# Sums of squares as two rounded products, with the rounding on ScalarE and the remainder on GpSimd

## Chip, cores and metric

One Trainium2 chip, one core. The metric is the device time of one execution of the whole program in microseconds; lower is better. TensorE multiplies, VectorE and ScalarE work on tiles in SBUF and PSUM, GpSimd works on SBUF, SyncE issues most DMAs. The engines run side by side, each in the order of its own program, and wait for each other by semaphores.

## What is computed

A decoder layer with two branches over 1024 tokens: branch A is a gated linear recurrence (4 heads of width 128), branch B is differential attention (4 heads). Both end, head by head, in an RMS norm over the head's 128 channels:

```python
def rms_norm(x, gain):
    xf = x.astype(jnp.float32)
    xf = xf * lax.rsqrt(jnp.mean(xf * xf, axis=-1, keepdims=True) + RMS_EPS)
    return (xf * gain.astype(jnp.float32)).astype(x.dtype)

proj = h @ w_in[l]                       # 1024 x 1024 times 1024 x 6144
o_a = hgrn2_chunked(q, k_in, i, log_f)   # recurrence, per head
o_a = rms_norm(o_a, hg_norm_gain) * silu(hg)
o_b = diff_attention(dq, dk, dv, lam)    # two softmaxes, per head
o_b = rms_norm(o_b, diff_norm_gain) * (1.0 - lam_init) * silu(dg)
y = sigmoid(ma) * (o_a @ w_branch_a) + sigmoid(mb) * (o_b @ w_branch_b)
x = x + gate * rms_norm(y @ w_out, g_post)
```

All data is float32.

## The kernel before

The input projection is done by a seven-product scheme (Winograd's form of Strassen's): the weights come in 24 groups, and each group takes seven products of 512x512 blocks, M1, M2, M6, M5, M7, M3, M4 in this order. A product is done in three rounded parts: each operand is split into a rounded part ("hi", type fp32r, which TensorE multiplies in one pass) and a remainder ("lo"), and hi x hi, lo x hi and hi x lo are added up in a PSUM bank (lines 959 to 961). For four blocks of 128 rows that makes twelve matmuls per product.

For the weights, ScalarE writes the rounded part (`weight_high`, line 1225, a Copy into type fp32r) and GpSimd the remainder (`low`, line 647, a subtraction). GpSimd also makes the sums of weight blocks that the scheme needs (`combine`, line 628): one ahead of a group (`first_sum`), three in M6, one in M3. `weights(g, m)` holds GpSimd's work for one product. The ring of split weights has three places, so GpSimd starts on a product's weights when the product three before it has ended. `weight_high` for M6, M5, M7 and M3 waits until the sum that it rounds has been made; for M3 that is the fifth sum of the group.

Everything else is woven into the projection by hand. Time is counted in half steps: a half step is one half of a product (six matmuls), and 56 of them (28 products) are the round of one head. Tables give, for each piece of work, the half step of its head's round at which an engine comes to it. `units(m)` lists TensorE's pieces ahead of half step m: scores `qk`, transposes `tr` of the probabilities, `pv`, transposes `vt`, `dvt` and `kt`, levels `lev` and `st` and `o` of the recurrence, and the sums of squares `ssa` and `ssb`. ScalarE and VectorE loop over the same half steps; a piece that ScalarE or VectorE does for half step m comes in its queue after the work of half step m-1. At every even half step ScalarE first does `event` (evicts the product before) and then `weight_high` for the product two ahead. Pieces of branch A use the PSUM bank `by` and the transposes of branch B the bank `bx`; each unit waits until the one before it in its bank has been evicted.

The recurrence of head h runs in round h and up to half step 20 of the next; the attention of head h runs in round h+1. So at the end of a round the attention of one head ends while the recurrence of the next comes to its last pieces: `kt` at half steps 50 and 51, `st` at 53 and 54, `o` at 56 and 57.

The norms go like this, for each head in two halves of 512 tokens. VectorE clips the output (`clip_a` from `oa` into `k`, half steps 58 and 59; `clip_b` from `ob` into `sig` or the front of `p1`, 30 and 46). ScalarE squares in place (lines 1351 and 1358). TensorE multiplies by a 128x128 matrix of ones, which adds up over the channels and spreads the sum over all partitions (lines 840 and 843). ScalarE evicts with the scale and the epsilon, VectorE takes a reciprocal (`over`, lines 1744 and 1745), ScalarE a root, and VectorE multiplies (`finish`, lines 1758 and 1759) and reports by `s_oah` or `s_obh`. The eviction of the projection into the second half of `gate_b` (the M4 event at half step 56 of a round, line 1165) waits for `s_obh` of both halves.

Around the recurrence's sums, at half step 60, ScalarE also does the Exps of the first row of scores (`exps`, lines 1232 and 1240), and the scores of the second row (`qk`, line 774, half step 63) wait until these have read the bank `sp`.

Of the kernel before, what the change touches and what calls it, by code (L numbers as in the profile page):

```python
# [18 lines left out]
HALF = 512  # L19
# [90 lines left out]
TR_AT = [(8, 9), (13, 14), (18, 19), (23, 24), (28,), (33,), (37,), (41,)]  # L110
PV_AT = [11, 16, 21, 26, 30, 35, 39, 43]
DVT_AT = (0, 3)
SSB_AT = (34, 50)
CLIPB_AT, SQB_AT, OVERB_AT, ROOTB_AT, FINB_AT = (30, 46), (31, 47), (42, 51), (45, 53), (47, 54)
GATEB_AT, MULB_AT = (10, 13), (11, 14)
F_AT = (10, 12)
F_SCALE_AT = (10, 15)
LEV_AT = [18, 23, 28, 32, 37, 41, 45, 48]
PAIR_AT = [s + 1 for s in LEV_AT[1:]]
VT_AT, KT_AT, ST_AT, O_AT, SSA_AT = (21, 26), (50, 51), (53, 54), (56, 57), (61, 63)  # L120
CLIPA_AT, SQA_AT, OVERA_AT, ROOTA_AT, FINA_AT = (58, 59), (59, 60), (63, 70), (73, 73), (75, 76)
GATEA_AT, MULA_AT = (25, 28), (26, 29)
GATEA_0, MULA_0 = (30, 33), (31, 34)
SUM_HIGH_AT = {16: M6, 20: M5, 24: M7, 28: M4}
SUM_LOW_AT = {17: M6, 21: M5, 26: M7, 30: M4}
EVICT_AT = {19: (2, 0), 23: (2, 1), 27: (3, 0), 29: (3, 1)}
# [2 lines left out]
GATE_SUM_AT = [4 * ROUND_SLOTS + e for e in (12, 13, 23, 24, 27, 30, 33, 38)]  # L129
GATE_AT = 4 * ROUND_SLOTS + 43  # L130
PIECES = [(0, 2), (2, 4), (4, 8)]


def units(m):
# [39 lines left out]
def row_no(h, i):  # L174

    return NT * h + NT - 1 - i
# [30 lines left out]
def build(nc, x, c, w_ada, b_ada, g_pre, g_post, w_in, lb_logits, hg_norm_gain, lambda_q1, lambda_k1,  # L207
          lambda_q2, lambda_k2, diff_norm_gain, w_branch_a, w_branch_b, w_out, out):
    ctx = ExitStack()
    with ctx:  # L210
# [4 lines left out]
        def block_at(name, at, n=1, dt=F32, shape=None):  # L215
            return nc.alloc_sbuf_tensor_at(name, shape or [P, int(n * 1024)], dt, offset=START + int(at * BLOCK))
# [36 lines left out]
        va_tok = block_at("va_tok", 46)  # L253
        p0 = [block_at(f"p0_{n}", 47 + n) for n in range(2)]
        p1 = block_at("p1", 49)
        at = block_at("at", 50)
        gate_b = block_at("gate_b", 51)
        oa = block_at("oa", 52)
# [75 lines left out]
        def sem(name):  # L334
            return ctx.enter_context(nc.semaphore(name))
# [50 lines left out]
        s_sqb = sem("s_sqb")  # L386
        s_clipa, s_clipb = sem("s_clipa"), sem("s_clipb")
        s_sqa = sem("s_sqa")
        s_rva, s_rvb = sem("s_rva"), sem("s_rvb")
        s_rta, s_rtb = sem("s_rta"), sem("s_rtb")  # L390
        s_oah = sem("s_oah")
# [211 lines left out]
        def _(pool):  # L603
# [52 lines left out]
            def first_sum(g):  # L656

                for e in (0, 2):
                    pool.wait_ge(s_wq[g % 2][e], 16 * (g // 2 + 1))
                combine(w_raw[g % 2][2], w_raw[g % 2][0], w_raw[g % 2][2], ALU.subtract)  # L660
# [30 lines left out]
            for v in range(8):  # L691
# [2 lines left out]
                pool.wait_ge(s_wq[j // 2][2 * (j % 2) + kh], 16)  # L694
                split(v, 0, w_raw[j // 2][2 * (j % 2) + kh])
            first_sum(2)
            for g in range(2, GROUPS):
                for m in range(PROD):
                    weights(g, m)
                if g + 1 < GROUPS:  # L700
                    first_sum(g + 1)
# [50 lines left out]
        def _(pe):  # L752
            def unit(u):
# [25 lines left out]
                if name == "tr":  # L779
                    i, half = divmod(n, 2)  # L780
                    pe.wait_ge(s_comb, row_no(h, i) + 1)
                    for kk in range(4 * half, min(i + 1, 4 * half + 4)):
                        last = pe.transpose(bx[:, (kk % 4) * P:(kk % 4 + 1) * P], p0[i % 2][:, kk * P:(kk + 1) * P],  # L783
                                            ident[:, :])
                elif name == "pv":
                    i = n
                    pe.wait_ge(s_xa, x_act(("tr", h, 2 * i + (i >= 4))) + 1)
                    for kk in range(i + 1):
                        last = pe.matmul(by[:, 0:P], va_tok[:, kk * P:(kk + 1) * P], at[:, kk * P:(kk + 1) * P],  # L789
                                         start=(kk == 0), stop=(kk == i))  # L790
                elif name in ("vt", "dvt"):
                    if name == "vt" and h == 0:
                        pe.wait_ge(s_pja, 5 + n)
                    else:
                        pe.wait_ge(s_pjd, dve_reads(at_product(h, 1 if name == "vt" else 2, M3 if n else M2)))
                    for kk in range(4):
                        cc = 4 * n + kk
                        last = pe.transpose(bx[:, kk * P:(kk + 1) * P], stage[:, cc * P:(cc + 1) * P], ident[:, :])
                elif name == "lev":
                    if n == 0:  # L800
                        pe.wait_ge(s_f, 2 * h + 2)
                        pe.wait_ge(s_pja, act_reads(at_product(h, 0, M4)))
                        if h:
                            pe.wait_ge(s_pjd, dve_reads(at_product(h, 0, M7)))
                    else:
                        pe.wait_ge(s_upd, 8 * h + n)
                    for cc in range(NT):
                        for z in range(2):
                            zs = slice(cc * P + 64 * z, cc * P + 64 * z + 64)
                            zp = slice(64 * z, 64 * z + 64)  # L810
                            if n == 0:
                                last = pe.matmul(by[zp, cc * 64:(cc + 1) * 64], k[:, zs], q[:, zs], start=True, stop=True)
                            elif n < 7:
                                qv = q[:, zs].rearrange("p (b s j) -> p b s j", s=2, j=LEVELS[n - 1])[:, :, 1, :]
                                last = pe.matmul(by[zp, cc * 32:(cc + 1) * 32], k[:, zs], qv, start=True, stop=True)  # L815
                            elif z == 0:
                                last = pe.matmul(by[zp, cc * 64:(cc + 1) * 64], k[:, zs],
                                                 q[:, cc * P + 64:(cc + 1) * P], start=True, stop=True)
                elif name == "kt":
                    pe.wait_ge(s_upd, 8 * h + 8)  # L820
                    for kk in range(4):
                        cc = 4 * n + kk
                        last = pe.transpose(by[:, kk * P:(kk + 1) * P], k[:, cc * P:(cc + 1) * P], ident[:, :])
                elif name == "st":
                    pe.wait_ge(s_ya, y_act(("kt", h, n)) + 1)
                    for cc in range(4 * n, min(4 * n + 4, NT - 1)):
                        cs = slice(cc * P, (cc + 1) * P)
                        last = pe.matmul(by[:, (cc % 4) * P:(cc % 4 + 1) * P], kt[:, cs], v_tok[:, cs], start=True, stop=True)
                elif name == "o":
                    pe.wait_ge(s_yd, y_dve(("st", h, 1)) + 1)  # L830
                    pe.wait_ge(s_upq, len(LEVELS) * (h + 1))
                    for cc in range(4 * n, 4 * n + 4):
                        cs = slice(cc * P, (cc + 1) * P)
                        dst = by[:, (cc % 4) * P:(cc % 4 + 1) * P]
                        last = pe.matmul(dst, v_tok[:, cs], sc[:, cs], start=True, stop=(cc == 0))
                        if cc > 0:
                            last = pe.matmul(dst, st[:, (cc - 1) * P:cc * P], q[:, cs], start=False, stop=True)
                elif name == "ssa":
                    pe.wait_ge(s_sqa, 2 * h + n + 1)
                    last = pe.matmul(by[:, :], ones[:, :], k[:, n * HALF:(n + 1) * HALF], start=True, stop=True)  # L840
                elif name == "ssb":
                    pe.wait_ge(s_sqb, 2 * h + n + 1)
                    last = pe.matmul(bx[:, :], ones[:, :], (sig, p1)[n][:, 0:HALF], start=True, stop=True)
                last.then_inc(s_unit[name], 1)


# [171 lines left out]
        def _(act):  # L1018
# [284 lines left out]
            for m in range(2 * PROD, SLOTS + 2):  # L1303
# [45 lines left out]
                for h, e in recurrence(m, SQA_AT):  # L1349
                    act.wait_ge(s_clipa, 2 * h + e + 1)  # L1350
                    act.activation(part(k, e), part(k, e), ACT.Square, scale=DOWN).then_inc(s_sqa, 1)
                for h, e in recurrence(m, ROOTA_AT):
                    act.wait_ge(s_rva, 2 * h + e + 1)
                    act.activation(part(rms, e), part(rms, e), ACT.Sqrt).then_inc(s_rta, 1)
                for h, e in attention(m, SQB_AT):
                    act.wait_ge(s_clipb, 2 * h + e + 1)
                    t = (sig, p1)[e][:, 0:HALF]
                    act.activation(t, t, ACT.Square, scale=DOWN).then_inc(s_sqb, 1)
                if m in SUM_HIGH_AT:
                    e = SUM_HIGH_AT[m]  # L1360
                    if e == M6:
                        act.wait_ge(s_t2, 4)
                    elif e == M5:
                        act.wait_ge(s_t1, 4)
                    elif e == M7:
                        act.wait_ge(s_t3, 1)
                    else:
                        act.wait_ge(s_t4, 1)
                    sum_high(e, b_raw[e])
# [627 lines left out]
```

## Time and profile before

| what | value |
|---|---|
| median of three runs | 878.23 us (877.15 to 878.45) |
| span of the profiled execution | 876.5 us |
| outside of that span, against the median | 1.7 us |
| TensorE matmul busy | 837.7 us |
| VectorE busy | 609.5 us |
| GpSimd busy | 476.7 us |
| ScalarE busy | 471.5 us |
| granted TensorE clock, mean | 0.993 of full speed |

The profile is of one execution. It gives the span from the first to the last instruction; a time of its own for that execution beyond the span is not given, and the median of the runs stands for it. In the rows further down, PE is TensorE, DVE VectorE, ACT ScalarE and POOL GpSimd; matmuls are pipelined, so starts of neighbours tell more than the length of one.

### The profile page before, as it was taken

The numbers are of one execution on the slowest core, as the hardware profiler recorded it, in microseconds if no ns is written. First come the engines' busy times: TensorE is split into PE (matmuls) and PEld (weight loads), VectorE is DVE, ScalarE is ACT, GpSimd is POOL, SyncE is SP. The second block draws the span as 40 slices with busy tenths as digits, with TensorE's granted clock in tenths as the row PEclk, the third lists the DMA queues.
The fourth block names the chain that finished last, engine by engine and source line by source line (L and its number), as shares of the span: only waits on it lengthen the run. The fifth ranks groups of instructions, "written<-read, shape, count | busy, mean of one in ns | idle before, by whom it ended". The sixth has DMA issues, their size and how long they took to land. (4 is left out here: it accounts for less than half of the span.)

```text
span 876.5 us, 13099 instructions
## 1 busy us (share of the span) xinstructions
PE 837.7 (96%) x4781; PEld 661.6 (75%) x4781; DVE 609.5 (70%) x712; ACT 471.5 (54%) x861; POOL 476.7 (54%) x363
## 2 busy tenths in 40 slices
PE   2799899999999999999999999999999999999997
PEld 2578687777877777876777777778788888887885
DVE  3888863798694897776887857996401265697775
ACT  7677333876345776436855437754454641333452
POOL 6053665455564545563454654666778712236884
PEclk9999999999999999999999999999999999999999
DMA  9912011102110120120121013151211561202222
GB/s 322 353 39 61 1 49 49 49 1 73 49 49 25 49 70 4 49 73 17 32 73 34 17 49 121 51 166 49 73 48 54 208 207 48 85 25 97 97 96 96
DMA packets 75586, 68.11 MB, mean 78 GB/s; under 512 B 3652, under 2 KB 65156, under 8 KB 75524
## 3 DMA queue, kind: packets, MB, share of 16 engines
q1 hardware_dynamic: 75408, 67.25, 23.9%
q8 instruction: 39, 0.64, 0.3%
q14 instruction: 23, 0.19, 0.1%
q10 hardware_dynamic: 116, 0.03, 0.0%
HBM read 58.88 MB, written 8.39 MB: 77 GB/s over the span
## 5 line engine op out<-in xcount | busy, mean ns | idle before, releaser
L647 POOL TENSOR_TENSOR w_lo<-w_raw,w_hi 128x512 fp32r<-128x512 f32 x140 | 189.8, 1357 | 250.1 <-ACT w_hi L1225 249.1
L959 PE MATMUL pj<-b_hi,w_hi 128*128 128x512 f32 x712 | 298.9, 420 | 2.2 <-issue 1.3
L961 PE MATMUL pj<-b_hi,w_lo 128*128 128x512 f32 x712 | 279.6, 393 | 0.0
L960 PE MATMUL pj<-b_lo,w_hi 128*128 128x512 f32 x712 | 278.7, 391 | 0.0
L959 PEld LDWEIGHTS pj<-b_hi,w_hi 128*128 128x128 f32 x712 | 134.2, 189 | 43.7 <-issue 12.5
L961 PEld LDWEIGHTS pj<-b_hi,w_lo 128*128 128x128 f32 x712 | 134.0, 188 | 29.8
L960 PEld LDWEIGHTS pj<-b_lo,w_hi 128*128 128x128 f32 x712 | 134.6, 189 | 25.8 <-issue 3.1
L1225 ACT ACTIVATE w_hi<-w_raw 128x512 fp32r<-128x512 f32 x132 | 82.8, 627 | 54.8 <-PE pj L961 50.4
L628 POOL TENSOR_TENSOR w_raw<-w_raw,w_raw 128x512 f32<-128x512 f32 x66 | 94.6, 1433 | 3.5 <-DMA w_raw<-in_w_in 0.6
L708 POOL TENSOR_TENSOR wb_lo<-wb_raw,wb_hi 128x512 fp32r<-128x512 f32 x16 | 22.7, 1420 | 63.3 <-ACT wb_hi L1295 63.3
L1240 ACT ACTIVATE p<-sp,cols 128x1024 f32<-128x1024 f32 (+7 forms) x64 | 46.9, 738 | 0.8
L1632 DVE TENSOR_TENSOR y_all<-pj,snap_a 128x512 f32<-128x512 f32 x8 | 5.5, 692 | 58.4 <-PE pj L961 58.4
L725 POOL TENSOR_TENSOR w_lo<-y_all,w_hi 128x512 fp32r<-128x512 f32 x24 | 37.6, 1587 | 15.0 <-ACT w_hi L1396 14.7
L1671 DVE TENSOR_REDUCE cols<-sp 128x2 f32<-128x2048 f32 (+7 forms) x32 | 43.5, 1358 | 1.1
L1251 ACT ACTIVATE at<-bx 128x512 f32<-128x512 f32 (+3 forms) x48 | 23.3, 485 | 37.5 <-PE bx L783 37.5
L1702 DVE COPY_PREDICATED sc<-mask,by 64x256 f32<-64x256 int32 x48 | 25.9, 541 | 23.9 <-PE by L815 20.1
L1670 DVE TENSOR_TENSOR sp<-sp,causal 128x256 f32<-128x256 f32 x32 | 13.7, 430 | 41.2 <-PE sp L774 41.1
L789 PEld LDWEIGHTS by<-at,va_tok 128*128 128x128 f32 x288 | 36.6, 191 | 5.1 <-issue 3.0
L774 PE MATMUL sp<-dk,dq 64*128 64x512 f32 (+3 forms) x192 | 39.6, 517 | 0.4
L789 PE MATMUL by<-at,va_tok 128*128 128x128 f32 x288 | 37.6, 276 | 1.4 <-ACT at L1251 1.4
L1295 ACT ACTIVATE wb_hi<-wb_raw 128x512 fp32r<-128x512 f32 x16 | 10.1, 631 | 51.9 <-PE bx L999 27.1
L628 POOL TENSOR_TENSOR w_sum<-w_raw,w_raw 128x512 f32<-128x512 f32 x22 | 31.4, 1429 | 9.6 <-PE pj L961 7.6
(290 smaller groups left out, 1637.6 us busy)
## 6 DMA issues: line engine op xcount, KB each, us to landing
w_raw<-in_w_in SPq DMA_DIRECT2D x96, 256.0 KB, 4.0
x_in<-in_x SPq DMA_DIRECT2D x8, 512.0 KB, 7.6
ada<-in_w_ada SPq DMA_DIRECT2D x16, 256.0 KB, 7.0
ada<-in_w_ada SPq DMA_DIRECT2D x8, 512.0 KB, 7.9
ada_g<-in_w_ada SPq DMA_DIRECT2D x8, 512.0 KB, 3.7
res<-in_x SPq DMA_DIRECT2D x8, 512.0 KB, 4.0
out_x<-rows_o SPq DMA_DIRECT2D x7, 512.0 KB, 2.9
o_kepta<-oa SPq DMA_DIRECT2D x4, 512.0 KB, 6.2
```

The source lines that it names most:

```text
L628: pool.tensor_tensor(dst[:, :], a[:, :], b[:, :], op).then_inc(s_wsum, 1)
L647: pool.tensor_tensor(w_lo[slot(v)][:, :], raw[:, :], w_hi[slot(v)][:, :].bitcast(F32), ALU.subtract).then_inc(s_wlo, 1)
L725: pool.tensor_tensor(in_four(w_lo[slot(v)][:, :]), raw, in_four(w_hi[slot(v)][:, :].bitcast(F32)), ALU.subtract).then_inc(s_wlo, 1)
L774: last = pe.matmul(sp[:, m, c0:c1_], dq[rows, i * P:(i + 1) * P], dk[rows, c0:c1_], start=True, stop=True)
L789: last = pe.matmul(by[:, 0:P], va_tok[:, kk * P:(kk + 1) * P], at[:, kk * P:(kk + 1) * P], start=(kk == 0), stop=(kk == i))
L959: pe.matmul(bank[:, :], wh, part(bh, kk), start=(fresh and kk == 0), stop=False, skip_group_check=True)
L960: pe.matmul(bank[:, :], wh, part(bl, kk), start=False, stop=False, skip_group_check=True)
L961: last = pe.matmul(bank[:, :], wl, part(bh, kk), start=False, stop=(kk == 3), skip_group_check=True)
L1225: act.activation(w_hi[slot(v)][:, :], raw[:, :], ACT.Copy).then_inc(s_whj, 1)
L1240: act.activation(dst[:, 0:w], sp[:, m, 0:w], ACT.Exp, bias=nm[:, 2 * (i % 2) + m:2 * (i % 2) + m + 1], scale=0.125, accum_out=den[:, 2 * ( ...
L1671: dve.reduce_max(mx[:, 0:2], sp[:, :, 0:w], AX_X).then_inc(s_max, 1)
L1702: ins = dve.copy_predicated(dst, mask.to_broadcast([64, NT, 32 // g, g]), src)
```

## The change

The sums of squares are no longer one float32 matmul each. ScalarE copies the square into a tile of type fp32r (`sqa_hi`, `sqb_hi`), GpSimd subtracts that from the square (`sqa_lo`, `sqb_lo`, in the place of the square), and TensorE multiplies ones first with the rounded part and then with the remainder. ScalarE does the Copy right behind the Square. GpSimd does the subtraction between two weight blocks, three products after the one at which ScalarE squares (`LOW_LEAD`). The sums move by one or two half steps (`SSA_AT`, `SSB_AT`), and with them `over`, the root and `finish` of the second half of branch B and the first `over` of branch A.

```diff
-SSB_AT = (34, 50)
-CLIPB_AT, SQB_AT, OVERB_AT, ROOTB_AT, FINB_AT = (30, 46), (31, 47), (42, 51), (45, 53), (47, 54)
+SSB_AT = (35, 52)
+CLIPB_AT, SQB_AT, OVERB_AT, ROOTB_AT, FINB_AT = (30, 46), (31, 47), (42, 53), (45, 55), (47, 56)
-VT_AT, KT_AT, ST_AT, O_AT, SSA_AT = (21, 26), (50, 51), (53, 54), (56, 57), (61, 63)
-CLIPA_AT, SQA_AT, OVERA_AT, ROOTA_AT, FINA_AT = (58, 59), (59, 60), (63, 70), (73, 73), (75, 76)
+VT_AT, KT_AT, ST_AT, O_AT, SSA_AT = (21, 26), (50, 51), (53, 54), (56, 57), (63, 65)
+CLIPA_AT, SQA_AT, OVERA_AT, ROOTA_AT, FINA_AT = (58, 59), (59, 60), (66, 70), (73, 73), (75, 76)
+LOW_LEAD = 3
+def squares_low(n):
+    out = []
+    for h in range(HEADS):
+        out += [("a", h, e) for e in range(2) if n == (ROUND_SLOTS * h + SQA_AT[e]) // 2 + LOW_LEAD]
+        out += [("b", h, e) for e in range(2) if n == (ROUND_SLOTS * (h + 1) + SQB_AT[e]) // 2 + LOW_LEAD]
+    return out
+            def square_low(kind, h, e):
+                if kind == "a":
+                    pool.wait_ge(s_sqah, 2 * h + e + 1)
+                    pool.tensor_tensor(part(sqa_lo, e), part(k, e), part(sqa_hi, e).bitcast(F32),
+                                       ALU.subtract).then_inc(s_sqal, 1)
+                else:
+                    pool.wait_ge(s_sqbh, 2 * h + e + 1)
+                    pool.tensor_tensor(sqb_lo[e][:, :], (sig, p1)[e][:, 0:HALF], sqb_hi[:, :].bitcast(F32),
+                                       ALU.subtract).then_inc(s_sqbl, 1)
             for g in range(2, GROUPS):
                 for m in range(PROD):
+                    for kind, h, e in squares_low(PROD * g + m):
+                        square_low(kind, h, e)
                     weights(g, m)
                 elif name == "ssa":
-                    pe.wait_ge(s_sqa, 2 * h + n + 1)
-                    last = pe.matmul(by[:, :], ones[:, :], k[:, n * HALF:(n + 1) * HALF], start=True, stop=True)
+                    pe.wait_ge(s_sqah, 2 * h + n + 1)
+                    pe.matmul(by[:, :], ones[:, :].bitcast(F32R), part(sqa_hi, n), start=True, stop=False)
+                    pe.wait_ge(s_sqal, 2 * h + n + 1)
+                    last = pe.matmul(by[:, :], ones[:, :].bitcast(F32R), part(sqa_lo, n), start=False, stop=True)
...
                     act.activation(part(k, e), part(k, e), ACT.Square, scale=DOWN).then_inc(s_sqa, 1)
+                    act.wait_ge(s_sqa, 2 * h + e + 1)
+                    act.wait_ge(s_unit["o"], 2 * h + 2)
+                    act.activation(part(sqa_hi, e), part(k, e), ACT.Copy).then_inc(s_sqah, 1)
...
                     act.activation(t, t, ACT.Square, scale=DOWN).then_inc(s_sqb, 1)
+                    act.wait_ge(s_sqb, 2 * h + e + 1)
+                    if e:
+                        act.wait_ge(s_unit["ssb"], 2 * h + 1)
+                    else:
+                        act.wait_ge(s_comb, row_no(h, 4) + 1)
+                    act.activation(sqb_hi[:, :], t, ACT.Copy).then_inc(s_sqbh, 1)
```

`ssb` in TensorE's program changes in the same way as `ssa`, with `sqb_hi` and `sqb_lo`.

## Rows read from the trace of the kernel before

**Rows 1.** The page's first part: busy us, share of span, instructions.

```profile
PE 837.7 (96%) x4781; PEld 661.6 (75%) x4781; DVE 609.5 (70%) x712; ACT 471.5 (54%) x861; POOL 476.7 (54%) x363
```

**Rows 2.** The page's groups: busy us, mean ns of one, idle before.

```profile
L647 POOL TENSOR_TENSOR w_lo<-w_raw,w_hi 128x512 fp32r<-128x512 f32 x140 | 189.8, 1357 | 250.1 <-ACT w_hi L1225 249.1
...
L1225 ACT ACTIVATE w_hi<-w_raw 128x512 fp32r<-128x512 f32 x132 | 82.8, 627 | 54.8 <-PE pj L961 50.4
```

**Rows 3.** Branch A's sums by line; TensorE's timeline: start, us, engine, line.

```profile
L840 PE MATMUL by<-k,ones x16: 590/592/697, 154.8 to 533.5; 128*128 128x512 f32 x16
...
278.66 0.39 PE L960 MATMUL pj<-b_lo,w_hi 128*128 128x512 f32 x1
278.89 0.39 PE L961 MATMUL pj<-b_hi,w_lo 128*128 128x512 f32 x1
...
280.21 0.40 PE L960 MATMUL pj<-b_lo,w_hi 128*128 128x512 f32 x1
```

**Rows 4.** ScalarE's timeline around branch A's sums, second head.

```profile
278.25 0.62 ACT L1225 ACTIVATE w_hi<-w_raw 128x512 fp32r<-128x512 f32 x1
...
282.37 0.20 ACT L1240 ACTIVATION_READ_ACCUMULATOR p<-sp,cols 128x1 f32 x1
282.46 0.63 ACT L1351 ACTIVATE k<-k 128x512 f32<-128x512 f32 x1
...
283.94 0.64 ACT L1225 ACTIVATE w_hi<-w_raw 128x512 fp32r<-128x512 f32 x1
...
288.10 0.59 ACT L1251 ACTIVATE at<-bx 128x512 f32<-128x512 f32 x1
```

**Rows 5.** TensorE's timeline there: the second scores, the second half of transposes.

```profile
282.83 1.77 PE L774 MATMUL sp<-dk,dq 64*128 64x512 f32 x8
...
288.74 0.44 PE L783 MATMUL bx<-ident,p 128*128 128x128 f32 x2
```

**Rows 6.** GpSimd's timeline: M3's sum there, and a remainder one round later.

```profile
280.23 1.29 POOL L628 TENSOR_TENSOR w_raw<-w_raw,w_raw 128x512 f32<-128x512 f32 x1
...
386.74 1.70 POOL L647 TENSOR_TENSOR w_lo<-w_raw,w_hi 128x512 fp32r<-128x512 f32 x1 [2.00 <-ACT w_hi L1225]
```

**Rows 7.** ScalarE's timeline around branch B's second sum and the round's end.

```profile
375.22 0.63 ACT L1358 ACTIVATE p<-p 128x512 f32<-128x512 f32 x1 [3.76 <-DVE p L1740]
...
376.24 0.62 ACT L1225 ACTIVATE w_hi<-w_raw 128x512 fp32r<-128x512 f32 x1
...
379.30 0.60 ACT L1267 ACTIVATE kt<-by 128x512 f32<-128x512 f32 x1
...
389.81 0.60 ACT L1165 ACTIVATE gate_b<-pj 128x512 f32<-128x512 f32 x1 [3.23 <-PE pj L961]
...
392.67 0.59 ACT L1272 ACTIVATE oa<-by 128x512 f32<-128x512 f32 x1
```

**Rows 8.** TensorE's timeline there: the second `kt`, both halves of `o`.

```profile
380.29 0.60 PE L823 MATMUL by<-ident,k 128*128 128x128 f32 x4
...
390.27 0.68 PE L835 MATMUL by<-sc,v_tok 128*128 128x128 f32 x4
...
393.32 0.49 PE L835 MATMUL by<-sc,v_tok 128*128 128x128 f32 x2
```

**Rows 9.** VectorE's timeline there.

```profile
375.83 0.75 DVE L1759 SCALAR_TENSOR_TENSOR ob<-ob,cols,gate_b 128x512 f32<-128x512 f32 x1
...
379.52 3.35 DVE L1744 RECIPROCAL sig<-sig 128x512 f32<-128x512 f32 x1 [0.57 <-ACT sig L1280]
...
384.57 0.29 DVE L1719 COPY st<-by 128x128 f32<-128x128 f32 x1 [0.37 <-PE by L828]
...
386.00 0.69 DVE L1632 TENSOR_TENSOR dk<-pj,snap_b 128x512 f32<-128x512 f32 x1
...
387.32 1.67 DVE L1759 SCALAR_TENSOR_TENSOR ob<-ob,cols,gate_b 128x512 f32<-128x512 f32 x1
388.91 1.10 DVE L1721 SCALAR_TENSOR_TENSOR st<-st,cols,by 128x128 f32<-128x128 f32 x3
```

More of the change, by code:

```diff
@@ L255, in build @@
         p1 = block_at("p1", 49)
+        sqa_hi = block_at("sqa_hi", 41, 1, F32R)
+        sqa_lo = block_at("sqa_lo", 37, 1, F32R)
+        sqb_hi = block_at("sqb_hi", 49.5, 0.5, F32R)
+        sqb_lo = [block_at(f"sqb_lo{e}", (54, 49)[e], 0.5, F32R) for e in range(2)]
         at = block_at("at", 50)
@@ L388, in build @@
         s_sqa = sem("s_sqa")
+        s_sqah, s_sqal = sem("s_sqah"), sem("s_sqal")
+        s_sqbh, s_sqbl = sem("s_sqbh"), sem("s_sqbl")
         s_rva, s_rvb = sem("s_rva"), sem("s_rvb")
@@ L838, in unit @@
                 elif name == "ssa":
-                    pe.wait_ge(s_sqa, 2 * h + n + 1)
-                    last = pe.matmul(by[:, :], ones[:, :], k[:, n * HALF:(n + 1) * HALF], start=True, stop=True)
+                    pe.wait_ge(s_sqah, 2 * h + n + 1)
+                    pe.matmul(by[:, :], ones[:, :].bitcast(F32R), part(sqa_hi, n), start=True, stop=False)
+                    pe.wait_ge(s_sqal, 2 * h + n + 1)
+                    last = pe.matmul(by[:, :], ones[:, :].bitcast(F32R), part(sqa_lo, n), start=False, stop=True)
                 elif name == "ssb":
-                    pe.wait_ge(s_sqb, 2 * h + n + 1)
-                    last = pe.matmul(bx[:, :], ones[:, :], (sig, p1)[n][:, 0:HALF], start=True, stop=True)
+                    pe.wait_ge(s_sqbh, 2 * h + n + 1)
+                    pe.matmul(bx[:, :], ones[:, :].bitcast(F32R), sqb_hi[:, :], start=True, stop=False)
+                    pe.wait_ge(s_sqbl, 2 * h + n + 1)
+                    last = pe.matmul(bx[:, :], ones[:, :].bitcast(F32R), sqb_lo[n][:, :], start=False, stop=True)
                 last.then_inc(s_unit[name], 1)
```

## Prediction

> **What bounds the kernel now.** I read the page first. TensorE is busy for 837.7 of 876.5 us, 96%; no other engine passes 76% [rows 1]. So TensorE sets the end, and its work falls one for one out of the time as long as nothing it needs comes later than it does now. That condition is the question, so the next views were the groups of the page (what one more conversion costs) [rows 2], then the timeline, engine by engine, around the sums of squares of the second head. Each sum is one float32 matmul of `ones` with 512 columns, recorded as two passes; the eight of branch A run from 154.8 to 533.5 us, two per head [rows 3], and branch B has eight as well. I call a half step one half of a product (six matmuls); 56 of them are one head's round. The numbers are those of the second head's sums; the other heads repeat the pattern.
>
> **What the change takes away.** Two neighbouring matmuls of a product start 0.23 us apart (278.66 and 278.89). Over a sum, the last matmul before it starts at 278.89 and the second one after it at 280.21, 1.32 us; two ordinary steps would be 0.46, so the old sum costs TensorE 0.86 us [rows 3]. The new sum is two matmuls whose operands are rounded like `w_hi` and `b_hi`. The trace shows no rounded matmul with `ones`; bounds are 0.46 (two steps) and 0.86 (no gain). I take 0.46, the rows with the same shape and rounding: 0.40 saved per sum, 16 x 0.40 = 6.4 us if every new operand is in time.
>
> **What it adds.** ScalarE gets 16 Copies of 128x512 at 0.63 us (the same form as `w_hi`), GpSimd 16 subtractions at 1.36 us (the form of `w_lo`) [rows 2], 10 and 22 us in all on engines busy for 54%. The shares don't matter; the places do. No DMA is added or moved; the store of `ob` goes out up to two half steps later, with the next weight loads a group away.
>
> *Branch A, first Copy.* It stands on ScalarE right behind the first Square, ahead of the block's `w_hi`, which started at 278.25, and ahead of the table load and the two Exps whose second sum is read out at 282.37 to 282.57 [rows 4]. These instructions follow each other without a gap, and the Copy waits for the Square's end, so all of it moves by 0.65 us: to 283.2. TensorE's next score block (L774) waits for these Exps. It started at 282.83 [rows 5]; without the old sum in front of it TensorE gets there at 281.97. It now waits until 283.25. The 0.86 saved is gone and 0.42 added. The first new sum then costs 0.46 instead of the 0.86 there was in that half step: +0.02.
>
> *Branch A, second remainder.* This is the expensive step. GpSimd's subtraction stands in its queue ahead of `weights(g, M3)`, and that begins with `combine(a12, a12, a21)`, the sum from which ScalarE makes the next `w_hi`. Before, GpSimd made this sum at 280.23 to 281.52 [rows 6], long before ScalarE took it at 283.94 [rows 4]. Now GpSimd first waits for the second Copy: its Square began at 282.46 [rows 4], now 283.11, so the Copy runs 283.77 to 284.40. Then the subtraction (1.36, [rows 2]), the sum (1.29) and two handovers of 0.1: `w_hi` can't start before 284.5 + 1.36 + 1.29 + 0.1 = 287.25, some 3.3 us late. ScalarE works in order; behind it wait the eviction of the first sum, `snap_a`, the following `w_hi` and the eviction of the transposes, about 0.5 us each (two such steps take 375.22 to 376.24 in [rows 7]): that eviction goes from 288.10 [rows 4] to 289.25 and ends at 289.85. TensorE's second half of transposes needs the bank. It started at 288.74 [rows 5], now at 289.9: +1.16. The second sum follows there, +0.46. Branch A: +1.6 us per head instead of -0.8.
>
> *Branch B, first sum.* The Copy comes when ScalarE waits for TensorE anyway, and GpSimd is ahead: -0.40 per head.
>
> *Branch B, second sum.* The same hold, and TensorE needs the result sooner. Square at 375.22 [rows 7], Copy until 376.5, subtraction and sum on GpSimd until 379.3, so `w_hi` goes from 376.24 [rows 7] to 379.4. Behind it: `snap_a`, another `w_hi`, and the eviction of the first transposes of k (`kt`), which moves from 379.30 [rows 7] (behind an old eviction that has gone) to 380.9 and ends at 381.5. The second transposes need it: they started at 380.29 [rows 8]; TensorE would be there at 379.43 and waits to 381.5, +1.2. The sum comes one half step later, +0.46: +1.67.
>
> Then `over` (a reciprocal of 3.35 us and a product of 0.69), which stood at 379.52 while TensorE transposed, comes two half steps later. That puts it between the two `st` units of VectorE, which ran at 384.57 and 388.91 [rows 9]. TensorE's `st` matmuls end 1.67 later, so VectorE does: first `st` 386.2 to 387.7, `over` to 391.75, the event (0.69) to 392.4, second `st` (1.10) to 393.5. The `o` matmul needs that and started at 390.27 [rows 8]: +3.3.
>
> Last, `finish` of `ob` moves behind the second `st`, to 393.5. Its two instructions took 0.7 and 1.67 us [rows 9], and ScalarE's eviction into `gate_b`, at 389.81 [rows 7], waits for them, now until 395.9. Three more ScalarE instructions and the eviction of the first `o` half (392.67 [rows 7]) follow, to 398.0; the second `o` half waits for that bank. It started at 393.32 [rows 8], with the shift 396.6; now 398: +4.6 in all. This part needs a following head's recurrence, so it occurs three times; the fourth saves 0.40.
>
> How long `finish` takes decides part of this. The same instruction takes 0.75 us at 375.83 and 1.67 us at 387.32 [rows 9], the second time beside a GpSimd subtraction of 1.70 us from 386.74 [rows 6]. With 0.75 the shift is 3.7. I take 1.67: it is the same place, with GpSimd's three sums of a new group due there.
>
> The Trainium skill, SBUF — State Buffer, section Who interferes with whom, says that a VectorE instruction with two SBUF inputs and a GpSimd instruction reading SBUF exclude each other, and the loser waits for the other's end. By that rule the 16 new subtractions can also hold VectorE; taken whole, 16 times the 1.36 us row is 21.8 us, an estimate that would only count where VectorE is late already. The 1.67 us row agrees with it: the subtraction ends at 388.44, and the product ends 0.55 us after that.
>
> **Sum.** 4 x 1.6 - 4 x 0.40 + 3 x 4.6 - 0.4 = +18.2 us on the profiled span of 876.5: 894.7. The span lies 1.7 below the median of the runs, 878.23, so the time is 896.4.
>
> **Rivals.**
> Everything hidden (faster). ScalarE and GpSimd are idle for 46% of the span [rows 1]; if the held `w_hi` and the late `over` were met before TensorE asks, the 6.4 us would remain: 871.8. It decides at the eviction of the transposes: later than 288.7 TensorE stalls, earlier it doesn't. Against it: two of the operands, the Exps (282.57 against 282.83) and the `kt` eviction (379.90 against 380.29), have only 0.26 and 0.39 us of slack now, and the Copy alone takes 0.65 of the first [rows 4, 5, 7, 8].
> The held sum costs nothing, the rest holds. Then branch A is +0.42 - 0.40 + 0.46 = +0.48 per head, and `over` and `finish` give about +2.5 in three heads: 1.9 - 1.6 + 7.5 - 0.4 = +7.4, 885.6. For it: ScalarE has idle time right there that my chain may use otherwise. Against: `weight_high` waits for that very sum.
> The new sums are no shorter than the old (the change doesn't do what it says). 16 x 0.40 more: 902.8. Against: all rounded products of the trace step at 0.23.
> VectorE is held by GpSimd in more than that one place: at the scores' combine and at `over` as well, 0.92 us (1.67 less 0.75, [rows 9]) for the two sums of each head that are tight, branch A's second and branch B's second: 8 x 0.92 = 7.4 more, 903.8. For it: the one row that shows the wait. Against: a reciprocal and the reads of PSUM have one SBUF operand, and none of them is drawn out beside GpSimd in these rows. The page of the Trainium skill named above states the rule behind it.
>
> **How the numbers follow.** Forecast 0.66, its own range 890 to 902.5 (the 24.6 us of stalls that it holds, 18.2 and the 6.4 saved, taken at three quarters and at five quarters). All hidden 0.11; held sum free 0.12; no shorter 0.05; port 0.03; something else near no change 0.03. The range 880 to 904 leaves out the hidden case and some of the tails. A measurement of this kernel tells some 0.2%, 1.8 us, from no change: faster 0.11, same 0.03, slower 0.86.
>
> **What would show it.** In the trace after: the sum's two matmuls 0.46 us apart from their neighbours; the score block behind the first Square waiting for ScalarE's Exps; GpSimd idle ahead of the subtraction "from ScalarE", then its sum, then ScalarE's `w_hi` waiting for GpSimd with some 2 us; TensorE idle at the transposes (L783), the `kt` transposes (L823) and both halves of `o` (L835), together over 20 us. If TensorE shows no idle time there, the prediction is wrong and the first rival right; if it waits at `o` only, the second.

## The result and the profile after

The changed kernel takes 907.62 us against 877.69 us before (medians of four each). One of its four executions, the profiled one, took 4677 us; the other three lie between 905.49 and 908.91 us, and from them comes the ratio, 1.0331, 95% interval 1.0312 to 1.0349. It is 3.3% slower. The sign was forecast; the size, 896.4, was not, and the range, 880 to 904, ends short of it.

The same kernel was run again for a profile. That run gave 907.61 us.

> The changed kernel again, unaltered, for a profile of an execution like the timed ones (the profile that came with the result is of an execution of 4677 us, which no other run repeats). Expected: 905 to 909 us. Theory of the prediction: TensorE idle at four places of a head's round (scores at half step 63, second transposes at 65, second kt, both halves of o), together some 24.6 us over the run. As the time came out 11.5 us above the forecast, either these stalls are larger than worked out, or a second cause adds to them: the granted clock fell from 0.993 to between 0.986 and 0.989 in the timed runs, so waits of TensorE may cost a slow stretch after them. Rival to the prediction's main step: GpSimd's subtractions hold VectorE, and TensorE waits for VectorE, not for ScalarE.

Its page, first part (as in [rows 1]), of a span of 906.7 us:

```profile
PE 837.4 (92%) x4781; PEld 664.8 (73%) x4781; DVE 609.2 (67%) x712; ACT 480.3 (53%) x877; POOL 498.9 (55%) x379
```

TensorE is busy for as long as before, and the span is 30.2 us longer. Busy time alone would show nothing: the shorter sums are hidden in it, and so is time at a lower clock. The view of the waits, of TensorE alone, says where the span went (engine, tile and line; for whom; us in total, times, longest):

```profile
PE bx L812 <- ACT at L1284: 8.1, 7, 1.8
...
PE by L852 <- ACT kt L1300: 7.0, 3, 2.3
PE bx L812 <- DVE p L1795: 5.9, 6, 3.1
PE sp L803 <- ACT p L1273: 5.7, 4, 1.6
PE by L864 <- DVE st L1763: 5.0, 3, 1.7
...
PE by L864 <- ACT oa L1305: 3.3, 3, 1.1
```

These are 35.0 us. The kernel before had 3.7 us in their place (2.3 at the transposes for VectorE's `p`, 1.4 at `pv`, which now find their operands ready), so 31.3 are new. Of these, 28.0 stand at the places named ahead: scores (L803), second transposes (L812, for ScalarE), second `kt` (L852), both halves of `o` (L864). One wait of 3.15 us does not: in the fourth head TensorE waits at the transposes for VectorE's `p`.

The chain of branch A, second head, on ScalarE (timeline; answers to [rows 4], 8.3 us later on the clock of the run):

```profile
286.03 0.63 ACT L1384 ACTIVATE k<-k 128x512 f32<-128x512 f32 x1 [0.54 <-DVE k L1773]
286.70 0.63 ACT L1387 ACTIVATE sqa_hi<-k 128x512 fp32r<-128x512 f32 x1
...
292.11 0.63 ACT L1387 ACTIVATE sqa_hi<-k 128x512 fp32r<-128x512 f32 x1
...
296.41 0.63 ACT L1258 ACTIVATE w_hi<-w_raw 128x512 fp32r<-128x512 f32 x1 [3.19 <-POOL w_raw L644]
...
298.42 0.60 ACT L1284 ACTIVATE at<-bx 128x512 f32<-128x512 f32 x1
```

and on GpSimd (answers to [rows 6]) and TensorE (to [rows 5]):

```profile
292.81 2.26 POOL L717 TENSOR_TENSOR sqa_lo<-k,sqa_hi 128x512 fp32r<-128x512 f32 x1 [2.87 <-ACT sqa_hi L1387]
295.04 1.28 POOL L644 TENSOR_TENSOR w_raw<-w_raw,w_raw 128x512 f32<-128x512 f32 x1
...
291.70 1.77 PE L803 MATMUL sp<-dk,dq 64*128 64x512 f32 x8 [1.37 <-ACT p L1273]
...
299.07 0.66 PE L812 MATMUL bx<-ident,p 128*128 128x128 f32 x4 [1.72 <-ACT at L1284]
```

The reader sees the hold link by link: Copy, subtraction, then M3's sum, then ScalarE idle for 3.19 us at `w_hi`, and the transposes' eviction behind it. The one link that was sized wrong is the subtraction, 2.26 us instead of 1.36. VectorE had started a product of two SBUF tiles 0.17 us earlier and ran until 293.92:

```profile
292.64 1.28 DVE L1795 SCALAR_TENSOR_TENSOR p<-p,cols,p 128x1024 f32<-128x1024 f32 x1
```

The subtraction ends 1.15 us after that end, close to the 1.29 us of the subtraction before it, at 287.41, which met no such product. The Trainium skill, SBUF — State Buffer, section Who interferes with whom, says that whichever of the two starts first has the shared port and the other waits; this row agrees (2.26 us, ended 1.15 us after VectorE). The prediction used the rule for VectorE waiting on GpSimd only. Here it is GpSimd that waits, and it is in the chain.

Branch B's second sum, second head (answers to [rows 7 to 9]): ScalarE, GpSimd and TensorE, then VectorE at the round's end.

```profile
389.95 0.63 ACT L1258 ACTIVATE w_hi<-w_raw 128x512 fp32r<-128x512 f32 x1 [3.12 <-POOL w_raw L644]
...
391.48 0.59 ACT L1300 ACTIVATE kt<-by 128x512 f32<-128x512 f32 x1
...
407.97 0.60 ACT L1198 ACTIVATE gate_b<-pj 128x512 f32<-128x512 f32 x1 [3.36 <-DVE ob L1801]
...
386.42 1.73 POOL L721 TENSOR_TENSOR sqb_lo<-p,sqb_hi 128x512 fp32r<-128x512 f32 x1 [3.23 <-ACT sqb_hi L1400]
388.11 1.75 POOL L644 TENSOR_TENSOR w_raw<-w_raw,w_raw 128x512 f32<-128x512 f32 x1
...
392.12 0.75 PE L852 MATMUL by<-ident,k 128*128 128x128 f32 x4 [2.34 <-ACT kt L1300]
...
393.52 0.63 PE L994 MATMUL pj<-b_hi,w_lo 128*128 128x512 f32 x1
393.95 0.63 PE L992 MATMUL pj<-b_hi,w_hi 128*128 128x512 f32 x1
...
405.82 0.68 PE L864 MATMUL by<-sc,v_tok 128*128 128x128 f32 x4 [1.66 <-DVE st L1763]
...
399.87 3.35 DVE L1786 RECIPROCAL sig<-sig 128x512 f32<-128x512 f32 x1
...
404.46 1.10 DVE L1763 SCALAR_TENSOR_TENSOR st<-st,cols,by 128x128 f32<-128x128 f32 x3
```

The reciprocal now stands between the two `st` units and `o` waits 1.66 us; the wait at `kt` is 2.34 us. Here too GpSimd met VectorE's products of two SBUF tiles (`k` from 386.32 to 387.00, `q` from 387.52 to 388.70): the subtraction took 1.73 us and M3's sum 1.75, where the prediction took 1.36 and 1.29, and each ended 1.15 to 1.16 us after the product that it met. What was not forecast is in the two rows behind `kt`: matmuls of 128x512 start 0.43 us apart (393.52 to 393.95) instead of 0.23. The view of windows shows why (third last number: granted clock):

```profile
380.00:392.00 12.00, 9.56 (x55) 7.37 (x53) 9.70 (x14) 5.01 (x9) 6.12 (x5) 1.00 0.01 2
392.00:396.00 4.00, 3.88 (x12) 3.20 (x13) 0.36 (x1) 1.20 (x3) 2.48 (x3) 0.57 0.41 120
```

Behind the wait TensorE is granted 0.57 of its clock over 4 us, so mostly the lower level, 1.2 instead of 2.4 GHz. That loses 0.43 x 4 = 1.7 us. The other two rounds with a `kt` wait (2.32 us each) show 0.57 over 4 us as well, from 259 and from 525.5: 5.1 us together.

With that the account closes: 31.3 us of waits, 5.1 us of lower clock, less the 6.4 us saved by the sums, is +30.0; the span grew by 30.2.

### The profile page after: what moved, and what is told of

The parts are those of the page before. It is cut to its first block and busy times, and to the rows that moved or that the text cites. A ratio compares the mean times of both kernels' runs of the same rounds, so it can differ in the third digit from the quotient of the medians.

```text
span 4675.5 us, 13147 instructions
## 1 busy us (share of the span) xinstructions
PE 4653.6 (100%) x4781; PEld 3224.1 (69%) x4781; DVE 547.3 (12%) x712; ACT 494.5 (11%) x877; POOL 467.9 (10%) x379
## 5 line engine op out<-in xcount | busy, mean ns | idle before, releaser
L992 PE MATMUL pj<-b_hi,w_hi 128*128 128x512 f32 x712 | 1254.6, 1762 | 0.0
L993 PE MATMUL pj<-b_lo,w_hi 128*128 128x512 f32 x712 | 1204.0, 1691 | 0.0
L994 PE MATMUL pj<-b_hi,w_lo 128*128 128x512 f32 x712 | 1199.8, 1685 | 0.0
L992 PEld LDWEIGHTS pj<-b_hi,w_hi 128*128 128x128 f32 x712 | 628.6, 883 | 314.6 <-issue 313.6
L994 PEld LDWEIGHTS pj<-b_hi,w_lo 128*128 128x128 f32 x712 | 644.3, 905 | 288.9 <-issue 288.9
L993 PEld LDWEIGHTS pj<-b_lo,w_hi 128*128 128x128 f32 x712 | 660.0, 927 | 232.2 <-issue 232.2
L818 PEld LDWEIGHTS by<-at,va_tok 128*128 128x128 f32 x288 | 205.7, 932 | 25.0 <-issue 25.0
L803 PE MATMUL sp<-dk,dq 64*128 64x512 f32 (+3 forms) x192 | 208.8, 2429 | 0.0
L818 PE MATMUL by<-at,va_tok 128*128 128x128 f32 x288 | 202.4, 1047 | 0.0
L803 PEld LDWEIGHTS sp<-dk,dq 64*128 64x128 f32 x192 | 67.6, 847 | 118.0 <-issue 118.0
L844 PE MATMUL by<-q,k 128*64 128x32 f32 x768 | 124.6, 478 | 0.0
L812 PEld LDWEIGHTS bx<-ident,p 128*128 128x128 f32 x144 | 71.9, 501 | 65.7 <-issue 65.7
L812 PE MATMUL bx<-ident,p 128*128 128x128 f32 x144 | 109.9, 1010 | 0.0
```

What stands on the lines that cost most here:

```text
L803: last = pe.matmul(sp[:, m, c0:c1_], dq[rows, i * P:(i + 1) * P], dk[rows, c0:c1_], start=True, stop=True)
L992: pe.matmul(bank[:, :], wh, part(bh, kk), start=(fresh and kk == 0), stop=False, skip_group_check=True)
L993: pe.matmul(bank[:, :], wh, part(bl, kk), start=False, stop=False, skip_group_check=True)
L994: last = pe.matmul(bank[:, :], wl, part(bh, kk), start=False, stop=(kk == 3), skip_group_check=True)
```

## Experiments

Each run is compared with the kernel before on its own chip. The theory is that of the prediction (three holds); the rivals are that VectorE is what TensorE waits for, and that the new products aren't shorter. Where the times of two runs are set against each other, they may come from different chips, on which the kernel before takes 877.45 to 878.54 us.

**M3's sum first.** GpSimd makes M3's sum ahead of the subtraction.

```diff
                     if m == M3:
                         combine(a12, a12, a21, ALU.add)
+                    for kind, h, e in late:
+                        square_low(kind, h, e)
                     ring_free(v)
...
-                    for kind, h, e in squares_low(PROD * g + m):
-                        square_low(kind, h, e)
-                    weights(g, m)
+                    weights(g, m, squares_low(PROD * g + m))
```

> The changed kernel, but GpSimd makes M3's sum of weight blocks first and the subtraction after it, so that ScalarE's conversion is not held. Theory of the prediction: the hold is 1.2 us per head in branch A and the kt wait of 2.07 us in three heads, together some 11 us, and the waits behind over and finish stay: 907 less 11, about 896 us. If the stalls bring slow clock with them, more, down to 890. Rival (VectorE is what TensorE waits for): under 3 us, 904 us or more.

Measured: 890.92 us, ratio 1.0130 (1.0107 to 1.0153), 16.7 us less than the change. TensorE's waits (same view) for ScalarE fall from 8.1 to 1.1 us at the transposes and from 7.0 to nothing at `kt`, and the others stand nearly as they were:

```profile
PE bx L812 <- DVE p L1795: 6.1, 6, 3.2
PE sp L803 <- ACT p L1273: 5.7, 4, 1.6
PE by L864 <- DVE st L1763: 5.0, 3, 1.7
...
PE by L864 <- ACT oa L1305: 3.3, 3, 1.1
...
PE bx L812 <- ACT at L1284: 1.1, 3, 0.4
```

The hold is shown: one line of order in GpSimd's queue is worth more than half of the loss. It gives more than the 11 us expected: 14.0 us of waits go, and with them the 5.1 us of lower clock behind `kt`. In the profiled execution 3.4 us of lower clock came at another place, behind the fourth head's wait of 3.17 us.

**Over back ahead of st.**

```diff
-SSB_AT = (35, 52)
-CLIPB_AT, SQB_AT, OVERB_AT, ROOTB_AT, FINB_AT = (30, 46), (31, 47), (42, 53), (45, 55), (47, 56)
+SSB_AT = (35, 51)
+CLIPB_AT, SQB_AT, OVERB_AT, ROOTB_AT, FINB_AT = (30, 46), (31, 47), (42, 52), (45, 53), (47, 54)
```

> The changed kernel, with the second sum of branch B one half step earlier (51), its reciprocal at 52, ahead of the first st unit, and root and finish where they were before the change (53 and 54). Theory of the prediction: over and finish cost some 3 us in each of three heads, so 907 less 9, about 898 us; finish is then again ahead of the second st, as before. If the hold by M3's sum decides everything and the reciprocal only fills the wait: 905 or more. Rival (VectorE is what TensorE waits for): 10 us or more, 897 or less.

Measured: 908.21 us, ratio 1.0337 (1.0306 to 1.0368): no gain; the theory missed here. The waits at `o` are gone (0.6 us once is left), but the reciprocal now runs ahead of the first `st`, and TensorE's second `st` waits until VectorE has read the first from the bank (the view of the waits names no releaser for it, "issue"):

```profile
PE by L857 <- issue: 7.5, 4, 2.7
...
PE by L852 <- ACT kt L1300: 5.5, 3, 1.8
```

The timelines of VectorE and TensorE show the first `st` right behind the reciprocal, and the second matmuls starting 0.1 us after its end:

```profile
393.34 3.34 DVE L1786 RECIPROCAL sig<-sig 128x512 f32<-128x512 f32 x1
...
397.33 0.28 DVE L1761 COPY st<-by 128x128 f32<-128x128 f32 x1
397.65 1.12 DVE L1763 SCALAR_TENSOR_TENSOR st<-st,cols,by 128x128 f32<-128x128 f32 x3
...
398.87 0.91 PE L857 MATMUL by<-v_tok,kt 128*128 128x128 f32 x6 [1.88 <-issue]
```

The time is the one expected (905 or more) if the hold by M3's sum decided everything and the reciprocal only filled a wait. The rows show another reason: 7.7 us at `o` and 1.5 at `kt` went, and 6.7 came at `st` (7.5, 0.8 before) and 2.3 at a product that waits for `w_lo`. Once the sum is late, four microseconds of `over` have no free place on VectorE between `kt` and `o`.

**The two products alone.** From the kernel before, at its old places. ScalarE's Square writes the rounded tile itself. The kernel leaves out the Copy, the subtraction and the remainder: TensorE multiplies twice with the rounded part.

```diff
-                    act.activation(part(k, e), part(k, e), ACT.Square, scale=DOWN).then_inc(s_sqa, 1)
+                    act.activation(part(sqa_hi, e), part(k, e), ACT.Square, scale=DOWN).then_inc(s_sqa, 1)
...
-                    last = pe.matmul(by[:, :], ones[:, :], k[:, n * HALF:(n + 1) * HALF], start=True, stop=True)
+                    pe.matmul(by[:, :], ones[:, :].bitcast(F32R), part(sqa_hi, n), start=True, stop=False)
+                    last = pe.matmul(by[:, :], ones[:, :].bitcast(F32R), part(sqa_hi, n), start=False, stop=True)
```

> The kernel before with its old places, where ScalarE's Square writes the rounded type itself and TensorE multiplies twice with it: no Copy, no subtraction, no new wait. The remainders are left out and the rounded part counts twice. It measures what the two rounded products give by themselves. Prediction's term: 0.40 us for each of 16 sums, 6.4 us, so 871 us; a part of it is lost where the Exps of half step 60 end 0.26 us before TensorE asks (0.86 less 0.26 = 0.6 us in each of four heads at the first sum, made good only in part): 871 to 874. If the two rounded products are no shorter than the old sum: 878.

Measured: 876.61 us, ratio 0.9978 (0.9969 to 0.9988). A gain, so the new products are shorter and that rival falls. TensorE's rows show it directly: from the first matmul of a sum to the next matmul of the product are 0.45 us, where the old sum cost 0.86:

```profile
277.43 0.39 PE L842 MATMUL by<-sqa_hi,ones 128*128 128x512 f32 x1
...
277.88 0.39 PE L963 MATMUL pj<-b_hi,w_hi 128*128 128x512 f32 x1
```

But only 1.9 of 6.4 us are gained. TensorE's waits show where much of the rest went: 3.5 at `st` (0.8 before), and two that weren't there:

```profile
PE by L830 <- issue: 3.5, 4, 1.1
...
PE by L837 <- DVE st L1730: 1.4, 3, 0.5
...
PE sp L776 <- ACT p L1244: 1.2, 4, 0.5
```

All its waits together are 34.3 us, 31.3 before; 6.4 saved less these 3.0 is 3.4, and the profiled span is 3.3 us shorter. TensorE gets to its next operands earlier and finds VectorE and ScalarE not ready. Even free of cost, this change could bring little at the old places.

**Branch B's second sum as before.** Its sum is again one float32 product at half step 50, without Copy and subtraction, with `over`, root and `finish` at 51, 53 and 54.

```diff
-        out += [("b", h, e) for e in range(2) if n == (ROUND_SLOTS * (h + 1) + SQB_AT[e]) // 2 + LOW_LEAD]
+        out += [("b", h, 0)] if n == (ROUND_SLOTS * (h + 1) + SQB_AT[0]) // 2 + LOW_LEAD else []
...
+                    if n:
+                        pe.wait_ge(s_sqb, 2 * h + 2)
+                        last = pe.matmul(bx[:, :], ones[:, :], p1[:, 0:HALF], start=True, stop=True)
```

> The changed kernel, with the second sum of branch B (and its over, root and finish) as before the change; branch A and branch B's first sum stay changed. Theory (three holds in branch B: kt, over, finish): the trace of the changed kernel has waits of 7.0 us at kt and 8.3 us at o, and three stretches of 3.4 us at half clock behind kt, worth 1.7 us each; without them, and with 0.4 us of saving given up in four heads, 907.6 - 7.0 - 8.3 - 5.1 + 1.6, about 889 us. Rival (branch A is the greater part, and branch B's waits only take what branch A's would take later): 898 or more.

Measured: 888.91 us, ratio 1.0127 (1.0107 to 1.0146): as worked out from the trace, to 0.1 us. Some luck is in that: the three stretches of lower clock behind `kt` are gone, but the profiled execution has one of 1.7 us behind the fourth head's wait at the transposes, which the sum had left out. Against the kernel before on the same chip 11.5 us are left, so four of the sixteen sums carry some 18 of the 30 us.

**Squares and Copies behind the Exps.** On top of M3's sum first, in two versions: with `over` left at 66, and with `over` at 65. The one at 65, whose edit is shown, was run first; the one at 66 later, to part the two edits.

```diff
-VT_AT, KT_AT, ST_AT, O_AT, SSA_AT = (21, 26), (50, 51), (53, 54), (56, 57), (63, 65)
-CLIPA_AT, SQA_AT, OVERA_AT, ROOTA_AT, FINA_AT = (58, 59), (59, 60), (66, 70), (73, 73), (75, 76)
+VT_AT, KT_AT, ST_AT, O_AT, SSA_AT = (21, 26), (50, 51), (53, 54), (56, 57), (64, 65)
+CLIPA_AT, SQA_AT, OVERA_AT, ROOTA_AT, FINA_AT = (58, 59), (60, 60), (65, 70), (73, 73), (75, 76)
```

> As the run with M3's sum first; both Squares and Copies of branch A behind the Exps and the sums at 64 and 65, but the first over stays at 66 as in the change. It parts the two edits of the run at 884.8 us, where over went to 65 as well. Theory: the scores' waits go (5.7 to 1.3 us, 4.4 us), the fourth head's wait at the transposes stays (3.2 us, with some slow clock behind it): 890.9 - 4.4, about 886.5 to 888. If over at 66 doesn't cause the fourth head's wait: 884 to 885, and that wait is gone here too.

> As the run with M3's sum first, and in branch A both Squares and both Copies behind the Exps of half step 60, the sums at 64 and 65, the first over at 65 instead of 66. Theory (the Copy ahead of the Exps is what TensorE waits for at the scores, and the late over is what it waits for in the last head, where VectorE also makes the gate's sums): 5.7 us at the scores and 3.2 us at the fourth head's transposes go, with the 6.8 us of half clock behind them (3.4 us): 891 less 12, about 879 us. If the scores wait for something else: 886 or more.

Measured: 885.34 us with `over` at 66 (ratio 1.0100, 1.0074 to 1.0125), 884.81 with it at 65 (1.0078, 1.0056 to 1.0100). The wait at the scores falls from 5.7 to 1.3 us in both. In the run of the two products alone, where the Square stands ahead of the Exps and the Copy is left out, it is 1.2 us; so the Copy ahead of the Exps was its cause. The second expectation, 879, was 6 us too low: the fourth head's wait at the transposes, 3.2 us, fell to 1.9 already with `over` at 66 and is gone at 65, but 1.2 us came at `pv` instead, and the lower clock that was counted there is not in every execution. The times of the two versions differ by less than their scatter, so what `over` at 66 costs in time stays open. Where the fourth head's wait comes from is seen in VectorE's rows. In the kernel before, `over` ran ahead of VectorE's eviction of a product into `y` and filled a gap:

```profile
535.69 3.34 DVE L1744 RECIPROCAL rms<-rms 128x512 f32<-128x512 f32 x1
...
539.78 0.68 DVE L1632 TENSOR_TENSOR y<-pj,snap_a 128x512 f32<-128x512 f32 x1
```

In the changed kernel, `over` at 66 stands behind that eviction. VectorE is idle for 5.35 us first, and from there it works without a gap up to the combine that TensorE waits for:

```profile
566.95 0.69 DVE L1674 TENSOR_TENSOR y<-pj,snap_a 128x512 f32<-128x512 f32 x1 [5.35 <-PE pj L994]
567.55 3.34 DVE L1786 RECIPROCAL rms<-rms 128x512 f32<-128x512 f32 x1
...
587.77 1.02 DVE L1795 SCALAR_TENSOR_TENSOR p<-p,cols,p 128x768 f32<-128x768 f32 x1
...
588.93 0.63 PE L812 MATMUL bx<-ident,p 128*128 128x128 f32 x4 [3.15 <-DVE p L1795]
```

The second head has the same idle time (5.34 us) without such a wait; it does not have the gate's sums, which take VectorE from 578.90 to 582.35 here. With `over` at 65 the reciprocal starts ahead of the eviction into `y` again (541.52 and 545.51), and the wait is gone.

**Both together.** Squares behind the Exps, M3's sum first, `over` at 65, and branch B's second sum as before the change.

> As the run before, and branch B's second sum (with its over, root and finish) as before the change. Theory: the waits at o (8.3 us) go too, 12 of 16 sums are new and save 0.4 us each, 4.8 us: 873 us, faster than the kernel before. If new chains take the saving, as in the run with nothing but the two products (1.9 us of 6.4 kept): 876 to 878. Rival (VectorE held at the port by GpSimd's subtractions costs on its own): 880 or more.

Measured: 874.12 us, ratio 0.9957 (0.9940 to 0.9973), the fastest of all. The gain is small, 3.3 us or 0.4%, but its interval does not reach 1. Twelve sums at 0.40 us would save 4.8. TensorE's waits at these places are down to about what they were, but for 1.3 us at the scores:

```profile
PE bx L812 <- DVE p L1797: 2.5, 4, 0.8
PE by L818 <- ACT at L1288: 1.7, 4, 0.4
PE sp L803 <- ACT p L1277: 1.3, 3, 0.4
```

With all sixteen sums new, `over` of branch B at 51 and `finish` at 55:

```diff
-SSB_AT = (35, 52)
-CLIPB_AT, SQB_AT, OVERB_AT, ROOTB_AT, FINB_AT = (30, 46), (31, 47), (42, 53), (45, 55), (47, 56)
+SSB_AT = (35, 51)
+CLIPB_AT, SQB_AT, OVERB_AT, ROOTB_AT, FINB_AT = (30, 46), (31, 47), (42, 51), (45, 53), (47, 55)
```

> All 16 sums new, branch A as in the two runs before; branch B's second sum at half step 51, over at 51 ahead of the first st, finish at 55 behind the second st. Theory: VectorE does over some 1.5 us later than before the change, so TensorE waits for the first st (some 1 to 2 us in three heads), no wait at o: 873 - 1.6 + 5, about 876 us. If the second sum of branch B can't be had without a wait at o: 882 or more.

Measured: 879.26 us, ratio 1.0016 (1.0001 to 1.0031). TensorE's waits at `o` are gone and 4.4 us stand at `st` (0.8 before), as expected, but the time is 3 us over the expectation and no better than before. The profiled execution took 876.49 us at a granted clock of 0.994, the other nine 877.45 to 881.84 us at 0.989 to 0.993. Branch B's second sum doesn't pay in any place that was tried.

**The lower clock.** In the changed kernel, nine matmuls whose result nobody reads fill the wait at `kt`.

```diff
+                if name == "kt" and n == 1 and h:
+                    pe.wait_ge(s_exp, 16 * h)
+                    for _ in range(9):
+                        pe.matmul(sp[:, 1, 0:HALF], ones[:, :].bitcast(F32R), part(b_hi[M1], 0), start=True, stop=True)
```

> The changed kernel, with nine matmuls of rounded operands (some 2.06 us, into a bank that nobody reads) ahead of the second kt transposes in the second to fourth round, where TensorE waits 2.3 us. They do no useful work and leave the result as it is. Theory (the stretch of 3.4 us at half clock behind each of these waits comes from TensorE having stood idle there): the three stretches go and 1.7 us with each, 907.6 less 5, about 902.5 us. Rival (the clock falls for another reason, a heavier stretch ahead or the run's time): the stretches stay, 907 or more, since the nine matmuls only fill the wait.

Measured: 905.59 us, ratio 1.0317 (1.0301 to 1.0334). That is 2.0 us less than the change, where 5 were expected, and its interval overlaps the change's in the run above, 1.0314 to 1.0345: a gain in time is not shown. The windows of its trace around the second head's `kt` and around the fourth head's transposes:

```profile
390.00:394.00 4.00, 3.97 (x21) 3.39 (x22) 0.69 (x1) 1.72 (x3) 3.51 (x3) 1.00 0.40 115
...
582.00:590.00 8.00, 6.32 (x19) 5.16 (x20) 6.63 (x9) 3.65 (x7) 2.88 (x2) 0.57 0.01 2
```

The clock stays whole at `kt`, in all three rounds, though the filled wait ends no earlier: so TensorE's standing idle is the cause there. But in this execution the fourth head's wait of 3.1 us, which went by at full clock in the profile of the change, is followed by 0.57 over 8 us, 3.4 us lost. 5.1 less 3.4 is 1.7; this execution's span, 904.5, is 2.2 us shorter than that of the change. Whether the lower clock followed this wait differed from one execution to the next, and why stays open.

## Why the prediction was right or wrong

Right: that TensorE's chain decides and the shares of the other engines don't; the saving per sum, 0.40 us (0.45 us for the two products against 0.86, in the run that has nothing else); that the Copy ahead of the Exps gives back the first saving (1.37 us wait measured, 1.28 worked out); that M3's sum is held (shown by the run that reorders it); that `over` between the `st` units makes `o` wait (1.66, worked out 1.6). The second rival, a held sum that costs nothing, falls with the 16.7 us; the first, everything hidden, with the waits. The rival that VectorE is held by GpSimd at the scores' combine and at `over` has no row for it: in the second head they take 1.28 and 3.35 us, as before.

Wrong is the size, +18.2 against +30. The step that failed is the one named "Sum", which took 24.6 us of stalls as all there is. The runs put 31.3 us of waits and 5.1 us of lower clock in its place (the rows of the table leave out 0.1):

| term | in the forecast | measured |
|---|---|---|
| scores | 4 x 1.28 = 5.1 | 5.7 |
| second transposes | 4 x 1.16 = 4.6 | 7.0 |
| second `kt` | 3 x 2.07 = 6.2 | 7.0 |
| first `o` half | 3 x 1.6 = 4.8 | 5.0 |
| second `o` half | 3 x 1.3 = 3.9 | 3.3 |
| fourth head, combine late behind the moved `over` | none | 3.2 |
| lower clock behind `kt` | none | 5.1 |
| together | 24.6 | 36.3 |

Two terms are missing. The lower clock was not thought of: the trace of before grants the full clock from 150 to 700 us and has no wait over 0.8 us there. But earlier, in the first round, the same trace has the pattern once, one wait of 2.81 us and 0.66 of the clock soon behind it:

```profile
97.81 1.12 PE L815 MATMUL by<-q,k 128*64 128x32 f32 x32 [2.81 <-DVE k L1655]
...
100.00:104.00 4.00, 4.00 (x14) 3.16 (x12) 3.92 (x6) 1.12 (x2) 0.00 (x0) 0.66 0.00 0
```

So a price for what follows a forecast wait of 2.07 us could have been read there. The fourth head was taken as like the others ("the other heads repeat the pattern"), but its VectorE also makes the gate's sums. And the transposes and `kt` were sized too small: GpSimd's subtraction met VectorE's two-input products and took 2.26 and 1.73 us against 1.36 assumed, and at `kt` M3's sum took 1.75 against 1.29. That the meeting is the cause is read from the rows; no run takes it away. The rival about the port priced that at VectorE, not at GpSimd.

The expectation that `over` back at 52 would give 9 us failed for the reason of its run: it counted the wait removed and not the wait put in its place, one unit earlier.

## What to carry to other kernels

Before putting an instruction into an in-order queue, list what stands behind it there and who waits for each: here subtractions of some 2 us ahead of a sum that another engine needed cost 16.7 us in all, where the products saved 6.4. On an engine that is busy to the last slot, price a wait at more than its length, since the clock can fall behind it, and look for the one round that differs from the others. And try a change in parts: twelve of these sixteen sums pay once the order is right, four don't in the places tried.

## What was not expected of the hardware

Waits of TensorE of 2.3 us were followed by about half the clock (0.57 granted over 4 us, matmuls at 0.43 instead of 0.23 us), and filling the wait with matmuls that nobody reads kept it at 1.00. A wait of 3.1 us at another place was followed by full clock in one execution and by 0.57 over 8 us in another. And a GpSimd subtraction that started 0.17 us after a VectorE product of two SBUF tiles took 2.26 us, where another took 1.29.
